# Folding the decode rows of differential attention in the turn of the weights instead of after the loop

## The chip, the cores and the metric

The kernel runs on one core of a Trainium2 chip. The metric is the device time in microseconds of one execution, as the median of several; lower is better. The core's engines are TensorE (PE; its weight loads are PEld), VectorE (DVE), ScalarE (ACT), GpSimd (POOL) and SyncE (SP), which run their own instruction streams and wait for one another by semaphores.

## The reference, cut to what matters

One inference step of a two-layer decoder, for a prompt of 256 tokens and a sample group of 8 sequences with 8 new tokens each. The sample group attends to 1024 cached keys per sequence, which lie in 8 pages of 128. Layer 0 uses differential attention: each of 8 heads has two components, each with its own softmax, and the second is subtracted with a learned factor before the product with V. The result is normalised per head.

```python
def one(blk):
    bq, bpos = blk
    mask = k_pos[None, :] <= bpos[:, None]
    s = jnp.einsum('bqhcd,bkhcd->bhcqk', bq, k).astype(F32) * (HD_A ** -0.5)
    p = jax.nn.softmax(jnp.where(mask, s, -jnp.inf), axis=-1)
    a = p[:, :, 0] - lam * p[:, :, 1]
    return jnp.einsum('bhqk,bkhe->bqhe', a.astype(v.dtype), v)
...
of = of * lax.rsqrt(jnp.mean(of * of, axis=-1, keepdims=True) + RMS_EPS) * subln.astype(F32) * (1.0 - lam_init)
y = of.astype(x.dtype).reshape(b, n, H_A * 2 * HD_A) @ w_out
```

Around it stand projections, a mixture of 16 experts per layer, and in layer 1 a sparse attention chosen by an indexer. All is float32.

## The kernel before

The kernel is written by hand: every engine has its own order of instructions, and named semaphores tie them. SyncE loads everything large (pages, weights) into a ring of six slots, each load behind a wait for the use of what it overwrites.

The change lies in layer 0's attention. A loop over the eight sequences (`batch_a` on TensorE, ScalarE and VectorE, two sequences per round, `par` being 0 or 1) does for each sequence:

1. For each of 8 pages TensorE turns the keys with eight transposes (L782), ScalarE (L1430) and VectorE (L1912) copy them out of PSUM, and TensorE multiplies them with the queries of the sequence (L795). Between the pages the stages of one head of the prompt's attention are woven in (L723, L734, L746, L754; on VectorE L1843 to L1863). The scores of 128 rows (16 head components by 8 queries) and 1088 keys stand in PSUM.
2. VectorE takes the row maximum (L1917, L1921, L1922), and ScalarE the exponential of all 1088 columns into PR, with the row sums (L1506, `exp_done0`).
3. VectorE computes the reciprocal of the sums (L1926) and multiplies it with a sign column (L1927): 1 for the rows of the first component, minus lambda for those of the second. This is RC.
4. TensorE transposes the 128 x 1088 exponentials in nine pieces (L824) into three PSUM banks, ScalarE copies them to AT (L1430, `at0_evac`), and TensorE multiplies them with V (L834): 9 key blocks by 4 groups of 32 rows.
5. VectorE multiplies the result with RC on its way out of PSUM into OR (L1929, `o0_evac`).

The two components of a head are still in different rows then. After the loop four matmuls with the constant matrix `fold` (L846) add the rows of the two components of each head, into PSUM banks 4 to 7. ScalarE squares the prompt's outputs (from QKV) and the folded sample outputs (from PSUM, L1525), VectorE sums the squares (L1944), ScalarE takes the root (L1528), and VectorE normalises into QKV and OR (L1947, L1951). TensorE turns them (L666, L855) for the output projection (L888).

A transpose on TensorE is an instruction of its own form with the identity as one operand. In the trace it is one weight load and one matmul record; an fp32 matmul that is no transpose is two of each.

Of the kernel before, what the change touches and what calls it, by code (L numbers as in the profile page):

```python
# [25 lines left out]
ALU = mybir.AluOpType  # L26
ACT = mybir.ActivationFunctionType
AX = mybir.AxisListType

D = 1024  # L30
P = 128
KD = D // P
SEQ = 256
DB, DQ = 8, 8
# [24 lines left out]
AT_BANK = (7, 0, 1)  # L59
# [156 lines left out]
def build(nc, x_prompt, x_sample, cache_a_k, cache_a_v, cache_b_k, cache_b_v, cache_b_kidx, page_table,  # L216
# [5 lines left out]
    with ExitStack() as ctx:  # L222
# [5 lines left out]
        def S(name):  # L228

            base = stage_of(name)[0]  # L230
            if base not in sems:
                sems[base] = ctx.enter_context(nc.semaphore(base))
            return sems[base]

        def at(name, value):

            base, layer = stage_of(name)
            return S(name), value + (PER_LAYER[base] if layer else 0)
# [4 lines left out]
        QKV = sb("QKV", [P, 3, A_IN])  # L243
        KT = sb("KT", [P, KD, TOK])
        QB = sb("QB", [P, 2048])
        PR = sb("PR", [P, NK])
        KP = sb("KP", [P, 2048])
        OR = sb("OR", [P, 2048])
        SM = sb("SM", [P, 2, 512])
# [6 lines left out]
        PS = ctx.enter_context(nc.psum_tensor("PS", [P, 8, 512], F32))  # L256
        PSF = PS[:, :, :].rearrange("p b n -> p (b n)")

        def cst(name, rows=P):
            a, n = CONST[name]  # L260
            return C[0:rows, a:a + n]

        ident = cst("ident")
# [15 lines left out]
        SQUARES = (KP[:, 0:D], KP[:, D:2 * D], QB[:, 0:D], QB[:, D:2 * D])  # L279
# [11 lines left out]
        RELU = SPARE[:, 1600:2624]  # L291
        TURN_A, TURN_B = SPARE[:, 2624:2944], SPARE[:, 2944:3264]
        QCUR = SM[:, :, 0:256].rearrange("p u (h r) -> p u h r", h=HA)
        SMF = SM[:, :, :].rearrange("p u n -> p (u n)")
        GATE_MSG = SM[:, :, :]
        OB = SMF.rearrange("p (b u d) -> p b u d", b=DB, u=2)
# [9 lines left out]
        NMAX, SUMS, RC = small[:, 8:16], small[:, 16:24], small[:, 24:32]  # L306
        SUBLN, SGN, NLAM = small[:, 0:1], small[:, 1:2], small[:, 2:3]
        RMS = small[:, 32:64]
# [342 lines left out]
        def _(pe):  # L651
# [117 lines left out]
            for k in range(KD):  # L769
                ins = pe.transpose(PS[:, 0, k * NS:(k + 1) * NS], QKV[0:NS, 2, k * 128:(k + 1) * 128], ident[0:NS, 0:NS])  # L770
# [28 lines left out]
            def batch_a(b, par, i):  # L799
                stages = prompt_stages(0, b)  # L800
                for j in range(NPAGE + 1):
                    if j < NPAGE:
                        page_turn(b, j)
                    if j >= 1:
                        page_scores(b, par, j - 1)
                    if j < 5:
                        stages[j]()
                pe.wait_ge(*at("o0_evac", b + 1))
                for half in range(2):
                    for t in range(4):  # L810
                        h = 2 * t + half
                        ins = pe.matmul(PS[32 * t:32 * t + 32, 6, 0:NS], QCUR[:, par, h, :], KT[:, h, SEQ:TOK],
                                        start=(half == 0), stop=(half == 1))
                ins.then_inc(S("score0_mm"), 1)
                stages[5]()
                stages[6]()
                pe.wait_ge(*at("po0", b * 2 + 2))
                pe.wait_ge(*at("exp_done0", b + 2))
                for u in range(3):

                    for j in range(4 * u, min(4 * u + 4, 9)):
                        keys = min(128, NK - 128 * j)
                        c0 = (j % 4) * 128
                        ins = pe.transpose(PS[0:keys, AT_BANK[u], c0:c0 + 128], PR[:, 128 * j:128 * j + keys], ident)  # L824
                    ins.then_inc(S("at0_mm"), 1)
                pe.wait_ge(v_landed[par], i * 128 + 128)
                for j in range(NPAGE + 1):
                    keys = min(128, NK - 128 * j)
                    if j in (0, 4):
                        pe.wait_ge(*at("at0_evac", b * 3 + (1 if j == 0 else 3)))  # L830
                    for t in range(4):
                        v = vpage[:, par * NPAGE + j, 256 * t:256 * t + 256] if j < NPAGE else \
                            QKV[0:NS, 2, 2 * D + 256 * t:2 * D + 256 * t + 256]
                        ins = pe.matmul(PS[32 * t:32 * t + 32, 6, 256:512], AT[0:keys, j, 32 * t:32 * t + 32], v,  # L834
                                        start=(j == 0), stop=(j == NPAGE))
                ins.then_inc(S("pv0_mm"), 1)
# [4 lines left out]
                batch_a(i * 2 + 1, 1, i)  # L841


            for u in range(4):
                pe.wait_ge(*at("o0_evac", DB + 1 if u >= 2 else 2 * u + 3))
                pe.matmul(PS[:, 4 + u, :], cst("fold"), OR[:, 512 * u:512 * u + 512], start=True, stop=True)\  # L846
                  .then_inc(S("folded_mm"), 1)
            pe.wait_ge(*at("page_turn0_evac", 8 * DB + 2))
            pe.wait_ge(*at("kt_evac_dve", 8 * DB + 2))
            transposed(0, "outputs", lambda t, k: QKV[:, t, 128 * k:128 * k + 128],  # L850
# [1 line left out]
            for u in range(4):  # L852
                pe.wait_ge(*at("or_normed", 3 + u // 2))
                for j in range(4):
                    ins = pe.transpose(PS[:, 4 + u, j * 128:j * 128 + 128],  # L855
                                       OR[:, (4 * u + j) * 128:(4 * u + j + 1) * 128], ident)
# [530 lines left out]
            for t in range(2):  # L1387
                for g in range(KVB):
                    ins = pe.transpose(PS[:, t, g * 128:g * 128 + 128],
                                       QKV[:, t, DUP_K + g * 128:DUP_K + g * 128 + 128], ident)  # L1390
# [37 lines left out]
        def _(act):  # L1428
# [92 lines left out]

            act.wait_ge(*at("score0_mm", 9 * DB + 1))
            for t in range(4):
                act.wait_ge(*(at("po0", 16) if t < 2 else at("folded_mm", 2 * t - 2)))
                act.activation(SQUARES[t], QKV[:, t, 0:D] if t < 2 else PSF[:, D * t:D * t + D], ACT.Square)\  # L1525
                   .then_inc(S("exp_or_root"), 1)
            act.wait_ge(*at("sums", 5))
            act.activation(RMS[:, 0:32], RMS[:, 0:32], ACT.Sqrt, bias=cst("eps"), scale=1.0 / 128)\  # L1528
# [253 lines left out]
            for u in range(2):  # L1782
                act.wait_ge(*at("so_t1_mm", u + 1))
                for hp in range(2):
                    src = PS[64 * hp:64 * hp + 64, 4 + u, :].rearrange("p (b h c q) -> p b h c q", b=4, h=8, c=2)[:, :, :, hp, :]
                    for bb in range(4):
                        b = 4 * u + bb
# [11 lines left out]
        def _(ve):  # L1799
            chain = {"name": "vector_chain", "n": 0, "i": None, "per": 0}  # L1800

            def link(ins):

                chain["n"] += 1
                ins.then_inc(S(chain["name"]), 1)
                ve.wait_ge(*at(chain["name"], chain["n"] if chain["i"] is None else
                               chain["i"] * chain["per"] + chain["n"]))
# [94 lines left out]
            def batch_a(b, par):  # L1902
                scores, weights, outputs = prompt_stages(0, b)
                stages = {1: lambda: scores(0), 2: lambda: (weights(0), scores(1)), 3: lambda: weights(1),
                          4: lambda: outputs(0)}
                ve.tensor_copy(QCUR[:, par].rearrange("p h r -> p (h r)"), QB[:, bass.ds(b * 256, 256)])\
                  .then_inc(S("qcur"), 1)
                ve.tensor_copy(PSM[0], QKV[:, 0:2, bass.ds(b * 128, 128)]).then_inc(S("qchunk"), 1)
                for j in range(NPAGE):
                    ve.wait_ge(*at("page_turn0_mm", b * 16 + (2 * j + 2)))  # L1910
                    ve.wait_ge(*at("score0_mm", b * 9 + (max(j - 1, 0) + 1)))
                    ve.tensor_copy(KPG[:, j % 2, 4:8, :], PS[:, (2 * j + 1) % 4, :].rearrange("p (k n) -> p k n", k=4))\  # L1912
                      .then_inc(S("kt_evac_dve"), 1)
                    if j in stages:
                        stages[j]()
                ve.wait_ge(*at("score0_mm", b * 9 + 5))
                link(ve.tensor_reduce(small[:, 4:5], PS[:, 4, :], AX.X, ALU.max))  # L1917
                ve.wait_ge(*at("score0_mm", b * 9 + 10))
                a0 = CONST["newmask"][0]
                link(ve.tensor_tensor(PS[:, 6, 0:NS], PS[:, 6, 0:NS], C[:, bass.ds(b * NS + a0, NS)], ALU.add))  # L1920
                link(ve.tensor_reduce(small[:, 5:6], PSF[:, 2560:2048 + NK], AX.X, ALU.max))  # L1921
                ve.tensor_scalar(NMAX[:, par:par + 1], small[:, 4:5], small[:, 5:6], -SCALE, ALU.max, ALU.mult)\  # L1922
                  .then_inc(S("row_max0"), 1)
                outputs(1)
                ve.wait_ge(*at("exp_done0", b + 2))
                link(ve.reciprocal(RC[:, par:par + 1], SUMS[:, par:par + 1]))  # L1926
                link(ve.tensor_tensor(RC[:, par:par + 1], RC[:, par:par + 1], SGN, ALU.mult))  # L1927
                ve.wait_ge(*at("pv0_mm", b + 1))
                ve.tensor_scalar(OR[:, bass.ds(b * 256, 256)], PS[:, 6, 256:512], RC[:, par:par + 1], None, ALU.mult)\  # L1929
                  .then_inc(S("o0_evac"), 1)  # L1930

            ve.wait_ge(*at("places_zeroed", 128))
            ve.sem_inc(S("kt_evac_dve"), 2)
# [13 lines left out]
            link(ve.reciprocal(RMS[:, 0:32], RMS[:, 0:32]))  # L1947
            for t in range(4):
                o = (QKV[:, t, 0:D] if t < 2 else OR[:, D * (t - 2):D * (t - 1)]).rearrange("p (h d) -> p h d", h=8)
                x = o if t < 2 else PSF[:, D * t:D * t + D].rearrange("p (h d) -> p h d", h=8)  # L1950
                ve.tensor_tensor(o, x, RMS[:, 8 * t:8 * t + 8].unsqueeze(2).to_broadcast([P, 8, 128]), ALU.mult)\  # L1951
                  .then_inc(S("or_normed"), 1)
            ve.wait_ge(*at("or_normed", 4))

# [404 lines left out]
```

## Time and profile before

| | |
|---|---|
| median of 3 runs | 1394.7 us (1391.77 to 1396.19) |
| profiled execution, its own time | 1394.7 us |
| its span, first to last instruction | 1393.0 us |
| mean granted TensorE clock | 0.951 of full |
| TensorE busy | 1234.1 us, 89% |
| VectorE busy | 481.5 us, 35% |
| ScalarE busy | 348.6 us, 25% |
| attention over cached pages, layer 0 | about 128 to 332 us of the span |

The profile records when each instruction ran on its engine, which event ended an engine's idle time, and what clock TensorE was granted. A matmul's record is longer than the distance to the next one, since matmuls are pipelined; what a further one costs is read from a group's total. Busy shares are means over stages of different kind, so the rows below are from the stage around the change.

### The profile page before, as it was taken

What the parts mean: (1) busy time and instruction counts of PE and PEld (TensorE: products, weight loads), DVE (VectorE), ACT (ScalarE), POOL (GpSimd) and SP (SyncE); (2) the same over time, 40 slices, a digit from 0 to 9 for tenths busy, and PEclk for the clock granted to TensorE, in tenths of its full rate; (3) what the DMA queues carried; (4) which work ended last, traced back from release to release, by engine and by line L of the source; (5) the groups of instructions that cost most, each with busy time, mean ns of one, the idle gap of its engine ahead of it and who ended that gap; (6) DMA issues with size and microseconds to landing.
All of it is one profiled execution on the core that took longest, in us unless ns stands there. A gap on an engine that the chain in (4) does not pass through costs nothing.

```text
span 1393.0 us, 21343 instructions
## 1 busy us (share of the span) xinstructions
PE 1234.1 (89%) x7387; PEld 626.8 (45%) x7388; DVE 481.5 (35%) x1039; ACT 348.6 (25%) x761; POOL 89.4 (6%) x155
## 2 busy tenths in 40 slices
PE   8999898897969999988799992999978999988885
PEld 3445666665533333333355451566453333333232
DVE  1012545445341011111560966444252111111154
ACT  1112334434012112111133141555311111211111
POOL 1000000000100000000422241000100000000010
PEclk9999999999979999999899995999988999999988
DMA  9864879867349899999745101436744989999731
GB/s 346 345 240 146 344 299 349 347 264 276 131 170 378 308 380 404 404 401 401 254 141 190 46 26 56 119 118 208 261 181 173 393 295 402 406 403 400 296 119 38
DMA packets 144225, 364.32 MB, mean 262 GB/s; under 512 B 14832, under 2 KB 31248, under 8 KB 138784
## 3 DMA queue, kind: packets, MB, share of 16 engines
q1 hardware_dynamic: 134128, 327.74, 63.0%
q0 software_dynamic: 7344, 26.83, 5.5%
q10 hardware_dynamic: 2688, 8.91, 1.7%
q8 instruction: 36, 0.59, 0.2%
q14 instruction: 29, 0.24, 0.1%
HBM read 341.48 MB, written 21.97 MB: 261 GB/s over the span
## 4 chain that ended last, share of the span: by engine, by line
PE 70%; SPq 9%; DVE 9%; DMA 5%; issue 4%; ACT 3%; POOL 0%; DVEq 0%; ACTq 0%; POOLq 0%
PE PS L975 11%; SPq L419 8%; PE PS L699 6%; PE PS L996 6%; PE PS L1173 5%; PE PS L1130 5%; PE PS L888 5%; PE PS L919 5%; DMA ring<-in_moe_w_up 3%; PE PS L782 3%; PE PS L834 3%; PE PS L795 2%; PE PS L734 2%; PE PS L681 2%; PE PS L1380 1%
## 5 line engine op out<-in xcount | busy, mean ns | idle before, releaser
L975 PE MATMUL PS<-ring,QKV 128*64 128x512 f32 (+1 forms) x512 | 227.9, 593 | 22.4 <-DMA ring<-in_moe_w_up 18.6
L978 PE MATMUL PS<-ring,QKV 128*64 128x512 f32 (+1 forms) x512 | 228.0, 594 | 0.0
L1430 ACT ACTIVATE QKV<-PS 128x512 f32<-128x512 f32 (+4 forms) x180 | 94.9, 527 | 375.4 <-PE PS L996 106.1
L975 PEld LDWEIGHTS PS<-ring,QKV 128*64 128x64 f32 (+1 forms) x512 | 70.4, 140 | 165.2 <-issue 157.6
L996 PE MATMUL PS<-ring,QKV 128*64 128x512 f32 (+1 forms) x512 | 123.8, 598 | 0.2
L919 PE MATMUL PS<-X,QKV 128*64 128x512 f32 x432 | 104.5, 619 | 3.1 <-DVE QKV L2117 3.1
L2126 DVE TENSOR_TENSOR QKV<-QKV,PS 64x512 f32<-64x512 f32 (+1 forms) x32 | 21.7, 679 | 229.8 <-ACT QKV L1580 229.8
L1430 ACT ACTIVATE KP<-PS 128x512 f32<-128x512 f32 (+1 forms) x112 | 64.3, 580 | 114.5 <-PE PS L782 84.3
L699 PE MATMUL PS<-ring,XT 128*128 128x512 f32 (+1 forms) x320 | 87.7, 489 | 0.0
L2131 DVE COPY QKV<-PS 64x512 f32<-64x512 f32 (+1 forms) x32 | 22.2, 693 | 186.4 <-PE PS L996 186.4
L1130 PE MATMUL PS<-ring,XT 128*64 128x256 f32 (+1 forms) x256 | 75.7, 520 | 3.8 <-ACT XT L1430 3.8
L1580 ACT ACTIVATE QKV<-PS 64x512 f32<-64x512 f32 (+1 forms) x32 | 18.9, 591 | 238.2 <-PE PS L978 238.2
L1173 PE MATMUL PS<-ring,XT 128*64 128x256 f32 (+3 forms) x320 | 77.0, 446 | 1.5 <-DVE QB L2252 1.5
L1430 ACT ACTIVATE XT<-PS 128x512 f32<-128x512 f32 (+4 forms) x136 | 54.1, 443 | 90.0 <-PE PS L666 56.2
L978 PEld LDWEIGHTS PS<-ring,QKV 128*64 128x64 f32 (+1 forms) x512 | 70.5, 140 | 7.7 <-issue 7.7
L888 PE MATMUL PS<-ring,XT 128*128 128x512 f32 (+1 forms) x256 | 70.1, 488 | 2.8 <-issue 2.8
L782 PE MATMUL PS<-C,ring 128*128 128x128 f32 x512 | 69.2, 279 | 2.4 <-ACTq L1516 2.4
L996 PEld LDWEIGHTS PS<-ring,QKV 128*64 128x64 f32 (+1 forms) x512 | 37.7, 140 | 63.8 <-issue 63.8
L919 PEld LDWEIGHTS PS<-X,QKV 128*64 128x64 f32 x432 | 33.5, 142 | 64.9 <-issue 61.6
L782 PEld LDWEIGHTS PS<-C,ring 128*128 128x128 f32 x512 | 58.5, 143 | 9.4 <-issue 6.1
L699 PEld LDWEIGHTS PS<-ring,XT 128*128 128x128 f32 (+1 forms) x320 | 41.0, 163 | 46.7 <-issue 41.6
L1173 PEld LDWEIGHTS PS<-ring,XT 128*64 128x64 f32 (+1 forms) x320 | 38.3, 166 | 36.6 <-issue 29.8
(316 smaller groups left out, 1455.7 us busy)
## 6 DMA issues: line engine op xcount, KB each, us to landing
ring<-in_moe_w_gate SPq DMA_DIRECT2D x64, 1024.0 KB, 14.1
ring<-in_moe_w_up SPq DMA_DIRECT2D x64, 1024.0 KB, 14.3
ring<-in_moe_w_down SPq DMA_DIRECT2D x32, 2048.0 KB, 15.6
ring<-in_cache_a_k SPq DMA_DIRECT2D x64, 512.0 KB, 6.8
ring<-in_cache_a_v SPq DMA_DIRECT2D x64, 512.0 KB, 7.5
ring<-in_a_w_in SPq DMA_DIRECT2D x5, 2048.0 KB, 24.1
places<-OR POOLq DMA_DIRECT2D x8, 1024.0 KB, 17.0
ring<-in_ple_gate_w SPq DMA_DIRECT2D x4, 2048.0 KB, 17.1
```

Of the source, the lines that this page charges most:

```text
L419: sp.dma_start(ring[:, s, 2048 * half:2048 * half + 2048].rearrange("p (k n) -> p k n", k=4), w[layer, bass.ds(e, 1)].rearrange("a (k p) n ...
L699: ins = pe.matmul(PS[p0:p1, banks[u % 4], 0:c1 - c0], XT[:, k, t0:t0 + rows], wt[:, k, c0:c1], start=(k == 0), stop=(k == KD - 1))
L782: ins = pe.transpose(PS[:, (2 * j + half) % 4, k * 128:(k + 1) * 128], kpage[:, j, (4 * half + k) * 128:(4 * half + k + 1) * 128], ident)
L834: ins = pe.matmul(PS[32 * t:32 * t + 32, 6, 256:512], AT[0:keys, j, 32 * t:32 * t + 32], v, start=(j == 0), stop=(j == NPAGE))
L888: ins = pe.matmul(PS[p0:p1, 4 + u % 4, 0:c1 - c0], XT[:, k, t0:t0 + rows], w[:, k, c0:c1], start=(k == 0), stop=(k == KD - 1))
L919: ins = pe.matmul(PS[64 * half:64 * half + 64, bank, :], SEL[:, par, t, places:places + 64], X[:, t, 512 * half:512 * half + 512], start=( ...
L975: ins = pe.matmul(PS[0:m, 0, :], XE[:, k, 0:m], wg[:, k, :], start=(k == 0), stop=(k == KD - 1))
L978: ins = pe.matmul(PS[p1:p1 + m, 1, :], XE[:, k, 0:m], wu[:, k, :], start=(k == 0), stop=(k == KD - 1))
L996: ins = pe.matmul(PS[p1 * half:p1 * half + m, 6 + half, :], MHT[:, 0, k, 0:m], wd[:, k, 512 * half:512 * half + 512], start=(k == 0), stop ...
L1130: ins = pe.matmul(PS[p0:p1, 6 - j, 0:c1 - c0], XT[:, k, t0:t0 + rows], wg[:, k, c0:c1], start=(k == 0), stop=(k == KD - 1))
L1173: ins = pe.matmul(PS[p0:p1, B_BANK[n], 0:c1 - c0], XT[:, k, t0:t0 + rows], wt[:, k, c0:c1], start=(k == 0), stop=(k == KD - 1))
L1430: ins = act.activation(dst, src, ACT.Copy) if scale is None else \
```

## The change

The sign and the reciprocal are no longer applied to the result but to the fold matrix: VectorE writes `FOLD[:, par, :]`, which is `fold` with each row multiplied with RC, before the product with V. TensorE turns the exponentials with this matrix in place of the identity, as plain matmuls, and waits for it (`fold_ready`) in place of the exponential. AT then holds the weights of the two components already added. The result is copied out of PSUM, the four matmuls after the loop are gone, and the squares and the norm read OR.

```diff
+        FOLD = SM[:, :, 256:384]
...
                 pe.wait_ge(*at("po0", b * 2 + 2))
-                pe.wait_ge(*at("exp_done0", b + 2))
+                pe.wait_ge(*at("fold_ready", b + 1))
...
-                        ins = pe.transpose(PS[0:keys, AT_BANK[u], c0:c0 + 128], PR[:, 128 * j:128 * j + keys], ident)
+                        ins = pe.matmul(PS[0:keys, AT_BANK[u], c0:c0 + 128], PR[:, 128 * j:128 * j + keys],
+                                        FOLD[:, par, :], start=True, stop=True)
...
-            for u in range(4):
-                pe.wait_ge(*at("o0_evac", DB + 1 if u >= 2 else 2 * u + 3))
-                pe.matmul(PS[:, 4 + u, :], cst("fold"), OR[:, 512 * u:512 * u + 512], start=True, stop=True)\
-                  .then_inc(S("folded_mm"), 1)
...
-                act.wait_ge(*(at("po0", 16) if t < 2 else at("folded_mm", 2 * t - 2)))
-                act.activation(SQUARES[t], QKV[:, t, 0:D] if t < 2 else PSF[:, D * t:D * t + D], ACT.Square)\
+                act.wait_ge(*(at("po0", 16) if t < 2 else at("o0_evac", DB + 1)))
+                act.activation(SQUARES[t], QKV[:, t, 0:D] if t < 2 else OR[:, D * (t - 2):D * (t - 1)], ACT.Square)\
...
+                ve.tensor_scalar(FOLD[:, par, :], cst("fold"), RC[:, par:par + 1], None, ALU.mult)\
+                  .then_inc(S("fold_ready"), 1)
                 ve.wait_ge(*at("pv0_mm", b + 1))
-                ve.tensor_scalar(OR[:, bass.ds(b * 256, 256)], PS[:, 6, 256:512], RC[:, par:par + 1], None, ALU.mult)\
-                  .then_inc(S("o0_evac"), 1)
+                ve.tensor_copy(OR[:, bass.ds(b * 256, 256)], PS[:, 6, 256:512]).then_inc(S("o0_evac"), 1)
...
-                x = o if t < 2 else PSF[:, D * t:D * t + D].rearrange("p (h d) -> p h d", h=8)
-                ve.tensor_tensor(o, x, RMS[:, 8 * t:8 * t + 8].unsqueeze(2).to_broadcast([P, 8, 128]), ALU.mult)\
+                ve.tensor_tensor(o, o, RMS[:, 8 * t:8 * t + 8].unsqueeze(2).to_broadcast([P, 8, 128]), ALU.mult)\
```

## Rows read from the trace of the kernel before

**Rows 1.** The page's first part: TensorE's busy time, share, instructions.
```profile
PE 1234.1 (89%) x7387; PEld 626.8 (45%) x7388; DVE 481.5 (35%) x1039; ACT 348.6 (25%) x761; POOL 89.4 (6%) x155
```

**Rows 2.** Stretches: length, busy time per engine, PEclk, DMA share, GB/s.
```profile
174.13:199.06 24.93, 21.79 (x309) 15.90 (x309) 13.02 (x32) 10.31 (x25) 0.00 (x0) 1.00 0.89 337
199.06:225.12 26.06, 23.32 (x308) 16.67 (x309) 13.01 (x32) 10.42 (x25) 0.00 (x0) 0.93 0.81 318
```

**Rows 3.** Waits from 140 to 332 us: total, times, longest, in us.
```profile
PE PS L824 <- ACT PR L1506: 10.1, 8, 1.3
...
SPq L392 <- PE PS L782: 69.1, 25, 10.8
```

**Rows 4.** Timeline of a full-clock batch: start us, length us, engine, line.
```profile
173.88 0.19 ACT L1506 ACTIVATION_READ_ACCUMULATOR PR<-PS,small 128x1 f32 x1
174.11 0.16 DVE L1926 RECIPROCAL small<-small 128x1 f32<-128x1 f32 x1 [0.80 <-ACT PR L1506]
...
174.13 1.20 PE L824 MATMUL PS<-C,PR 128*128 128x128 f32 x9 [1.27 <-ACT PR L1506]
174.31 0.16 DVE L1927 TENSOR_TENSOR small<-small 128x1 f32<-128x1 f32 x1
174.82 1.24 ACT L1430 ACTIVATE XT<-PS 128x512 f32<-128x512 f32 x3 [0.75 <-PE PS L824]
...
175.47 3.66 PE L834 MATMUL PS<-ring,XT 128*32 128x256 f32 x64
...
179.93 0.48 DVE L1929 TENSOR_SCALAR OR<-PS,small 128x256 f32 x1 [5.46 <-PE PS L834]
...
180.73 0.29 DVE L1908 COPY XT<-QKV 128x256 f32 x1
...
181.07 0.44 PE L723 MATMUL PS<-C,XT 128*128 128x128 f32 x2 [0.35 <-DVE XT L1908]
```

**Rows 5.** Timeline of the tail after the eighth batch.
```profile
332.45 3.70 PE L846 MATMUL PS<-OR,C 128*128 128x512 f32 x8
...
332.74 0.48 DVE L1929 TENSOR_SCALAR OR<-PS,small 128x256 f32 x1 [5.46 <-PE PS L834]
...
333.14 2.33 DVE L1944 TENSOR_REDUCE small<-KP 128x8 f32<-128x1024 f32 x2
...
336.18 1.02 ACT L1525 ACTIVATE QB<-PS 128x1024 f32<-128x1024 f32 x1 [0.69 <-PE PS L846]
...
337.24 1.22 DVE L1944 TENSOR_REDUCE small<-QB 128x8 f32<-128x1024 f32 x1 [0.50 <-ACT QB L1525]
...
340.63 3.64 PE L666 MATMUL PS<-C,QKV 128*128 128x128 f32 x16 [4.49 <-DVE QKV L1951]
...
344.07 2.88 PE L855 MATMUL PS<-C,OR 128*128 128x128 f32 x16
```

**Rows 6.** Timeline, other instructions of the same forms in the batch.
```profile
172.15 0.71 PE L754 MATMUL PS<-QKV,G 128*128 x4 [0.47 <-ACT G L1430]
...
183.64 0.42 DVE L1843 SCALAR_TENSOR_TENSOR XT<-PS,C 128x256 f32<-128x256 f32 x1 [0.52 <-PE PS L734]
...
185.54 0.17 DVE L1851 RECIPROCAL small<-small 128x2 f32<-128x2 f32 x1 [0.26 <-ACT XT L1476]
...
185.94 0.29 DVE L1855 TENSOR_SCALAR XT<-XT,small 128x128 f32<-128x128 f32 x1
...
189.25 0.49 PE L754 MATMUL PS<-QKV,G 128*128 x2
```

**Rows 7.** Timeline of TensorE, the turn in a batch of the longer kind.
```profile
199.06 2.04 PE L824 MATMUL PS<-C,PR 128*128 128x128 f32 x9 [1.25 <-ACT PR L1506]
```

**Rows 8.** Short stretches, columns as in rows 2: the granted clock.
```profile
342.70:345.90 3.20, 3.20 (x17) 3.20 (x16) 1.18 (x2) 2.48 (x5) 0.00 (x0) 0.50 1.18 438
346.10:349.40 3.30, 2.64 (x13) 1.48 (x12) 0.00 (x0) 1.39 (x6) 0.00 (x0) 1.00 1.00 428
...
199.30:202.60 3.30, 3.30 (x25) 2.12 (x27) 0.10 (x1) 1.35 (x3) 0.00 (x0) 0.50 1.03 410
```

## The prediction, made before the change was built

> **What bounds the kernel now.** I read the page's busy times first: TensorE is busy 89% of the span and no other engine over 35% [rows 1]. That is a mean over stages, so the next question was what paces the stage that the change touches, the eight batches of paged attention in layer 0 (128 to 332 us). I cut the span from one first turn of the weights (L824) to the next, seven times. Four batches take 26.03 to 26.08 us and three 24.84 to 24.93 us; the long ones show a granted clock of 0.93 to 0.94, the short ones 1.00. One of each kind stands in [rows 2]. So a batch has a length that repeats to 0.1 us, and one stretch at half clock in it costs 1.15 us.
>
> The waits of this stage say who paces it. SyncE's page loads wait 69.1 us for TensorE's page turns, and no wait of TensorE in the stage is put down to a DMA [rows 3]. The loop is a hand-written order over TensorE, ScalarE and VectorE; the transfers follow it. TensorE's largest single wait is the one the change edits: 10.1 us over eight batches, before L824, for ScalarE's exponential [rows 3].
>
> Then the timeline of one full-clock batch [rows 4]. ScalarE reads out its accumulated sum at 173.88; at 174.11 VectorE starts the reciprocal and at 174.13 TensorE starts its nine transposes. ScalarE's three evacuations begin at 174.82, after the fourth transpose, and TensorE's product with V starts at 175.47, which is 1.34 us after the first transpose, when the first evacuation has landed. From there the product runs 3.66 us and more without a wait. VectorE has nothing to do between the sign product (174.31) and the evacuation of the result at 179.93.
>
> Last, the tail after the eighth batch [rows 5]: the fold (L846), two squares on ScalarE, sums on VectorE, a square root, and the turns of layer 0's output.
>
> **The change, part by part.**
>
> *The wait before the turn.* TensorE now waits for a scaled fold matrix, not for the exponential. VectorE must finish reciprocal, sign product and a new 128x128 tensor_scalar with a scalar from SBUF. The same trio stands elsewhere in the batch: reciprocal at 185.54, tensor_scalar of 128x128 at 185.94 for 0.29 us [rows 6], so 0.69 us from first start to last end. From VectorE's end to TensorE's start the trace has 0.05 us (L1908 starts at 180.73 and its 0.29 us end at 181.02; L723 starts at 181.07) [rows 4]. TensorE starts 0.74 us after the reciprocal does, where it now starts 0.02 us after it: +0.72 us a batch, 8 x 0.72 = **+5.8 us**. Nothing hides it: TensorE takes its instructions in order, and behind this wait stand the product with V and the next batch's page turns, on which ScalarE, VectorE and SyncE's next page loads wait in turn. Bounds: 0.5 us (an addition that costs only the 0.29 and a start) to 0.9 us, so 4 to 7 us.
>
> *The turn itself.* Nine transposes become nine fp32 matmuls with the same shapes. A transpose is one record; a plain fp32 matmul is two. L754's two matmuls are four records in 0.71 us and its single one is two records in 0.49 us [rows 6], so a further record costs 0.11 us; L824's nine records take 1.20 us [rows 4], of which some 0.27 is the last one's own length, so also some 0.11 each. Eighteen records: 0.49 + 16 x 0.11 = 2.25 us to the last end. Of these the last 0.27 are that record's own length, and the next instruction starts 0.11 after its start: 2.25 - 0.27 + 0.11 = 2.1 us from first turn to product. Is the evacuation still what the product waits for? The eighth record's start is at about 0.9, its result at 1.2, ScalarE's first copy takes some 0.6 (the three together 1.24 [rows 4]) and TensorE sees it 0.05 later, near 1.84: before 2.1. TensorE's own records now set the start. The third evacuation would land near 2.95 and is wanted only at the product's middle (2.1 + 1.6). So +0.76 us a batch (2.10 - 1.34), 8 x 0.76 = **+6.1 us**. Had the extra records been only added to the old time the bound is 9 x 0.11 = 1.0 a batch, 8 us; had the evacuation hidden all but what it already shadows, 0.5 a batch (1.84 - 1.34), 4 us.
>
> The rows on plain matmuls of this shape thus make one twice a transpose [rows 6]. The Trainium skill (TensorE: Matmul & The Clock Gate, Terms) says that on trn2 the transpose mode is four times faster for FP32. By that rule the estimate would be 4 x 0.11 = 0.44 us a matmul, another 1.8 us a batch and some 14.5 us in all; I go by the rows.
>
> *The evacuation of the result.* L1929 multiplies 128x256 from PSUM in 0.48 us [rows 4]; it becomes a copy. The cheapest row of that shape from PSUM is 0.42 us (L1843) [rows 6]. VectorE's next two copies and TensorE's L723, which sat idle before it, follow directly [rows 4], so 0.06 us a batch comes back: 7 x 0.06 = **-0.4 us** (0 to -0.6).
>
> *The fold at the end.* Eight records, 3.70 us of TensorE [rows 5], go. But their product is not what ends last. After: VectorE's copy ends near 333.16, ScalarE's squares of OR, now from SBUF, run 333.2 to 335.3. VectorE's four sums of some 1.17 each then follow one another from about 333.1: the last ends near 337.75, where it ended at 338.46 before (337.24 + 1.22) [rows 5]. So the cover of the removed work was VectorE's own four sums and the gain is **-0.8 us**, of 3.7 removed. If the sums were free, the squares would end at 335.3 and the gain would be -1.9: that is the lower bound; the upper is 0. The norm (L1951) reads SBUF for PSUM; I count nothing for that.
>
> *The clock.* TensorE's idle time before the turn grows from 1.27 to 2.0 us. Before, four of eight batches ran into a stretch at 0.50 right behind this gap; the turn then takes 2.04 us and not 1.20 [rows 7]. A longer gap before the work makes such stretches likelier, and the work that they hit is longer and no longer shadowed by an evacuation. One costs between 1.15 (the difference of [rows 2]) and 1.65 us (half of a stretch of 3.3 us wholly busy at 0.50 [rows 8]). I take six batches of eight at 1.5: 9.0 - 4 x 1.15 = **+4.4 us**. Bounds: none at all, -4.6; all eight at 1.65, +8.6.
>
> *Other queues.* SyncE's first expert loads wait for the last product with V, ScalarE and VectorE for TensorE; each is later by what the batches add. They cover nothing of it: the loads run ahead only until the ring is full, and the stream starts again when TensorE has used the first expert.
>
> Sum: 5.8 + 6.1 - 0.4 - 0.8 + 4.4 = **+15.1 us**. The profiled execution took 1394.7 us with a span of 1393.0, and 1394.7 is also the median of three. Forecast 1409.8, say 1410 us.
>
> **Rivals.**
>
> *A. As worked out*, some batches more at half clock: 1405 to 1415 us. 72%.
>
> *B. The clock relents.* After the gap TensorE does twice the records, which may hold the clock up, and no batch shows a stretch at 0.50. That gives 5.8 + 6.1 - 1.2 - 4.6 = +6.1, 1401 us. The trace speaks against transposes being what lets the clock fall: from 340.6 on, at 0.50, TensorE does nothing but transposes (L666, L855) [rows 5], and from 346.1 its granted clock is 1.00 [rows 8]. 10%. This is the mechanism for which the Trainium skill (TensorE: Matmul & The Clock Gate, Part 4) gives a rule: transpose mode doesn't count as busy for the clock gate in the same way. By that rule plain matmuls in their place would bring case B; the trace does not bear it out.
>
> *C. Worse than that.* Every batch hit, some twice, or the scaled fold slower than the trio: 11.9 - 1.2 + 8.6 and up to 5 more, 1414 to 1420 us. 10%.
>
> *D. The transfers pace the batch*, and what is added is taken out of slack, the end's saving stays: 1394.7 - 1.2 = 1393.5 us, or with fewer half-clock stretches 1389. For it: the batch moves 337 GB/s [rows 2], near what this kernel reaches elsewhere (410 to 438) [rows 8]. Against it: TensorE waits for no DMA in the stage, SyncE waits for TensorE [rows 3]. It decides only if of the 11.9 us more than 8 were absorbed. 4%.
>
> *E. The turn at four times.* Each plain matmul costs as much as four transposes, 0.44 us: nine 3.9 us, 1.8 us a batch above A, 1424 us. Against it stand the records of L754 [rows 6]. 2%. It is what the rule on the transpose mode in the Trainium skill (TensorE: Matmul & The Clock Gate, Terms) would give.
>
> The remaining 2% are shadows that I don't see, within 0.3%.
>
> **How the numbers follow.** A measurement tells this kernel from no change at about 0.3%, 4.2 us. A, B, C and E lie above that (94%), though the lowest of B would come near it; D splits into same and faster. Faster 0.02, same 0.05, slower 0.93. The range runs from B's value to the middle of C, leaving out D, half of C, E and a part of B: 1401 to 1417, with A's own 1405 to 1415 inside.
>
> **What the changed profile would show.** L824 with 144 records and not 72, starting 0.7 us later behind the exponential's read-out, released by VectorE; the product 2.1 us after the turn's start at full clock; the full-clock batch at 26.3 to 26.5 us; no L846, and the first sum of the tail directly behind the copy; the square root less than 1 us earlier relative to the last product. The forecast fails if full-clock batches stay under 25.5 us, if a record of the new matmul costs other than 0.11 us, or if the count of batches with a stretch at 0.50 is four or fewer.

## The result and the profile after

The changed kernel takes 1416.7 us, 22.0 us more than before (1394.6 us, four runs). The ratio is 1.0157, with an interval of [1.0135, 1.0180]. One of its four runs was disturbed (1878.8 us) and is left out of the ratio; the others are 1415.3 to 1417.5 us. The forecast was 1410 us, in a range of 1401 to 1417 us.

The interval allows 1413 to 1420 us, so it reaches beyond the upper end of that range.

The page of the changed kernel: TensorE's busy time grew by 12.4 us (an instruction at half clock counts longer in it), while its share fell from 89% to 88% (before: [rows 1]). So less than the whole 21.5 us of longer span is TensorE at work.

```profile
PE 1246.5 (88%) x7451; PEld 642.7 (45%) x7452; DVE 483.2 (34%) x1047; ACT 350.0 (25%) x761; POOL 90.0 (6%) x155
```

The changed kernel cut from turn to turn as in [rows 2]; five of seven stretches (length, busy times, granted clock, DMA share, GB/s).

```profile
149.47:177.28 27.81, 24.33 (x317) 18.46 (x318) 13.23 (x32) 10.44 (x25) 0.00 (x0) 0.93 0.77 299
177.28:206.69 29.41, 25.66 (x318) 18.90 (x318) 13.24 (x32) 10.55 (x25) 0.00 (x0) 0.90 0.75 284
...
234.65:262.72 28.07, 24.41 (x318) 18.53 (x318) 13.32 (x32) 10.43 (x25) 0.00 (x0) 0.94 0.80 307
262.72:289.08 26.36, 22.89 (x317) 17.00 (x318) 13.23 (x32) 10.43 (x25) 0.00 (x0) 1.00 0.80 311
...
317.23:346.36 29.13, 25.65 (x318) 18.89 (x318) 13.23 (x32) 10.55 (x25) 0.00 (x0) 0.90 0.28 105
```

One batch of seven keeps the full clock, at 26.36 us; all others, and the eighth, fell to half clock for a stretch, and two of them for longer (0.90). Before it was four of eight. A batch with such a stretch is called hit below, one without it clean. The waits of the stage (140 to 354 us) show who releases the turn now: VectorE, with 16.5 us in eight waits. It was ScalarE, 10.1 us [rows 3].

```profile
PE PS L825 <- DVE SM L1926: 16.5, 8, 2.1
```

The timeline of the full-clock batch, beside [rows 4] (start us, length us, engine, line):

```profile
261.67 0.19 ACT L1504 ACTIVATION_READ_ACCUMULATOR PR<-PS,small 128x1 f32 x1
261.89 0.16 DVE L1924 RECIPROCAL small<-small 128x1 f32<-128x1 f32 x1 [0.79 <-ACT PR L1504]
262.09 0.16 DVE L1925 TENSOR_TENSOR small<-small 128x1 f32<-128x1 f32 x1
262.28 0.28 DVE L1926 TENSOR_SCALAR SM<-C,small 128x128 f32<-128x128 f32 x1
...
262.72 2.39 PE L825 MATMUL PS<-SM,PR 128*128 128x128 f32 x18 [2.06 <-DVE SM L1926]
263.88 0.60 ACT L1428 ACTIVATE XT<-PS 128x512 f32<-128x512 f32 x1 [2.02 <-PE PS L825]
264.77 0.75 ACT L1428 ACTIVATE XT<-PS 128x512 f32<-128x512 f32 x2 [0.30 <-PE PS L825]
265.03 3.23 PE L836 MATMUL PS<-ring,XT 128*32 128x256 f32 x56
...
269.19 1.09 PE L783 MATMUL PS<-C,ring 128*128 128x128 f32 x8
269.41 0.42 DVE L1929 COPY OR<-PS 128x256 f32 x1 [6.84 <-PE PS L836]
...
270.29 0.44 PE L724 MATMUL PS<-C,XT 128*128 128x128 f32 x2
```

From the read-out to the turn it is 1.05 us, where [rows 4] have 0.25. Turn to product is 2.31 us, where it was 1.34, and ScalarE's first evacuation is done at 264.48, half a microsecond before the product: TensorE's own records set its start. A batch at half clock (TensorE alone), beside [rows 7]:

```profile
177.28 4.37 PE L825 MATMUL PS<-SM,PR 128*128 128x128 f32 x18 [2.06 <-DVE SM L1926]
181.59 0.66 PE L836 MATMUL PS<-ring,XT 128*32 128x256 f32 x4
```

The tail, beside [rows 5]:

```profile
353.81 0.64 PE L836 MATMUL PS<-QKV,XT 64*32 64x256 f32 x8
...
354.60 0.42 DVE L1929 COPY OR<-PS 128x256 f32 x1 [8.39 <-PE PS L836]
...
354.94 2.33 DVE L1943 TENSOR_REDUCE small<-KP 128x8 f32<-128x1024 f32 x2
355.06 2.00 ACT L1523 ACTIVATE QB<-OR 128x1024 f32<-128x1024 f32 x2 [2.70 <-DVE OR L1929]
...
357.19 2.33 DVE L1943 TENSOR_REDUCE small<-QB 128x8 f32<-128x1024 f32 x2
...
359.56 0.32 ACT L1526 ACTIVATE small<-small,C 128x32 f32<-128x32 f32 x1 [1.20 <-DVE small L1943]
...
361.67 3.65 PE L667 MATMUL PS<-C,QKV 128*128 128x128 f32 x16 [7.23 <-DVE QKV L1949]
```

VectorE's four sums follow its copy without a gap, and ScalarE's squares are done (357.06) before the third sum begins: the removed matmuls had been covered by the sums. From the last product's end to the output's turns it is 7.22 us, where it was 8.11.

Where the span's 21.5 us went: 0.6 ahead of the loop; 21.3 between the first page turn and the end of the last product (204.98 us before, 226.28 after); -0.9 in the tail; 0.2 from the output's turns to the projection, and 0.3 in all that follows.

### The profile page after: what moved, and what is told of

Its sections match the earlier page's. It is cut to its first block, busy times and chain, and to the rows that moved or that the text cites. A ratio compares the mean times of both kernels' runs of the same rounds, so it can differ in the third digit from the quotient of the medians.

```text
span 1414.5 us, 21479 instructions
## 1 busy us (share of the span) xinstructions
PE 1246.5 (88%) x7451; PEld 642.7 (45%) x7452; DVE 483.2 (34%) x1047; ACT 350.0 (25%) x761; POOL 90.0 (6%) x155
## 4 chain that ended last, share of the span: by engine, by line
PE 70%; DVE 9%; SPq 9%; DMA 5%; issue 4%; ACT 2%; POOL 0%; DVEq 0%; ACTq 0%; POOLq 0%
PE PS L973 11%; SPq L420 8%; PE PS L700 6%; PE PS L994 6%; PE PS L1171 5%; PE PS L1128 5%; PE PS L886 5%; PE PS L917 5%; PE PS L783 3%; DMA ring<-in_moe_w_up 3%; PE PS L836 2%; PE PS L825 2%; PE PS L796 2%; PE PS L735 2%; PE PS L682 2%
## 5 line engine op out<-in xcount | busy, mean ns | idle before, releaser
L783 PE MATMUL PS<-C,ring 128*128 128x128 f32 x512 | 69.1, 279 | 2.4 <-ACTq L1514 2.4
L783 PEld LDWEIGHTS PS<-C,ring 128*128 128x128 f32 x512 | 58.2, 143 | 9.4 <-issue 6.1
```

What stands on the lines that cost most here:

```text
L783: ins = pe.transpose(PS[:, (2 * j + half) % 4, k * 128:(k + 1) * 128], kpage[:, j, (4 * half + k) * 128:(4 * half + k + 1) * 128], ident)
```

## The experiments

Each was run beside the kernel before, of which the median was 1393.8 us for the first four, 1394.5 for the next four and 1394.2 for the last.

### The wait alone

```diff
-                pe.wait_ge(*at("exp_done0", b + 2))
+                pe.wait_ge(*at("fold_ready", b + 1))
...
                 link(ve.tensor_tensor(RC[:, par:par + 1], RC[:, par:par + 1], SGN, ALU.mult))
+                ve.tensor_scalar(FOLD[:, par, :], cst("fold"), RC[:, par:par + 1], None, ALU.mult)\
+                  .then_inc(S("fold_ready"), 1)
```

> The kernel before with the longer wait alone: VectorE writes the scaled fold matrix, TensorE waits for it, but still transposes with the identity, and the result is scaled and folded as before (the matrix is used by nobody). My account (wait and turn add up, and the longer idle gap before the turn is what brings more stretches at half clock): the full-clock batch grows from 24.9 to 25.6 us (+0.72), six or more of eight batches meet a stretch at 0.50 where four did, and the time is 1394.6 + 5.8 + 3 or more = 1403 to 1406 us. Rival (the gap does nothing to the clock, it is the doubled turn that brings the stretches): four batches with a stretch, 1400 to 1401 us.

Measured: 1406.2 us, ratio 1.0084 [1.0052, 1.0115]. Two batches, the turn that begins the first, and the prompt's first matmul (L724) behind the product in both, for the second with the page turn ahead of it (L783):

```profile
175.02:200.66 25.64, 21.76 (x308) 15.90 (x309) 13.30 (x32) 10.31 (x25) 0.00 (x0) 1.00 0.86 324
200.66:227.49 26.83, 23.28 (x308) 16.79 (x309) 13.30 (x32) 10.42 (x25) 0.00 (x0) 0.94 0.80 315
...
175.02 1.17 PE L825 MATMUL PS<-C,PR 128*128 128x128 f32 x9 [2.07 <-DVE SM L1929]
...
181.87 0.44 PE L724 MATMUL PS<-C,XT 128*128 128x128 f32 x2 [0.29 <-DVE XT L1909]
...
207.53 1.09 PE L783 MATMUL PS<-C,ring 128*128 128x128 f32 x8
...
208.70 0.44 PE L724 MATMUL PS<-C,XT 128*128 128x128 f32 x2
```

The full-clock batch, the second of the loop, is 0.71 us longer than the same one before (24.93 [rows 2]). TensorE's work is the same, 21.8 us busy. The idle gap before the turn grew from 1.27 to 2.07 us, by 0.80, and 0.09 of it came back: 0.03 us between turn and product, and 0.06 us in the idle time before L724, which is 0.29 us where it was 0.35 [rows 4]. Seven of eight batches now meet a stretch at half clock, where four did. So the longer gap alone brings more stretches, and the rival's four batches are out. It is the trace that decides this: one of the four runs took 1400.6 us, the rival's time, the others 1405.6 to 1409.6 us.

### The turn's form alone

```diff
-                        ins = pe.transpose(PS[0:keys, AT_BANK[u], c0:c0 + 128], PR[:, 128 * j:128 * j + keys], ident)
+                        ins = pe.matmul(PS[0:keys, AT_BANK[u], c0:c0 + 128], PR[:, 128 * j:128 * j + keys],
+                                        ident, start=True, stop=True)
```

> The kernel before with the turn's form alone: nine plain matmuls with the identity, waiting for the exponential as before, nothing else changed. My account: the full-clock batch grows from 24.9 to 25.6 us (+0.76: the turn 2.1 to 2.4 us long with TensorE's own records ahead of the product), the number of batches with a stretch at 0.50 stays near four as the gap is unchanged, each costing 1.6 in place of 1.15 us, and the time is 1394.6 + 6.1 + 1.8 = 1402 to 1403 us. Rival (the doubled turn brings the stretches): seven batches, 1407 us.

Measured: 1400.7 us, ratio 1.0056 [1.0035, 1.0076]. Two batches, and the turn that begins the second:

```profile
175.07:202.62 27.55, 24.55 (x318) 18.64 (x318) 13.02 (x32) 10.43 (x25) 0.00 (x0) 0.94 0.81 307
202.62:228.28 25.66, 22.93 (x318) 17.02 (x318) 13.02 (x32) 10.42 (x25) 0.00 (x0) 1.00 0.83 324
...
202.62 2.42 PE L824 MATMUL PS<-C,PR 128*128 128x128 f32 x18 [1.25 <-ACT PR L1507]
204.96 1.29 PE L835 MATMUL PS<-ring,XT 128*32 128x256 f32 x20
```

The time is 1 to 2 us below my own figure and far from the rival's. With the gap unchanged (1.25) three of eight batches meet a stretch (the first, the second and the eighth), one fewer than before, and those cost 1.5 to 1.7 us. The form of the turn does not bring them. Its own price is above what I had: turn to product takes 2.34 us. The clean batches are 25.66 and 25.85 us in turn; the fillers below show which lengths of the kernel before they are to be compared with.

### The tail alone

```diff
-            for u in range(4):
-                pe.wait_ge(*at("o0_evac", DB + 1 if u >= 2 else 2 * u + 3))
-                pe.matmul(PS[:, 4 + u, :], cst("fold"), OR[:, 512 * u:512 * u + 512], start=True, stop=True)\
-                  .then_inc(S("folded_mm"), 1)
...
-                act.activation(SQUARES[t], QKV[:, t, 0:D] if t < 2 else PSF[:, D * t:D * t + D], ACT.Square)\
+                act.activation(SQUARES[t], QKV[:, t, 0:D] if t < 2 else OR[:, D * (t - 2):D * (t - 1)], ACT.Square)\
...
```

> The kernel before without the four matmuls of the fold after the loop; squares and norm read OR, so the two components of a head are not added (that part of the computation is left out). The batches are untouched. My account (VectorE's four sums cover the fold): the turns of the output start 7.2 to 7.3 us after the last product with V where it was 8.1, and the time is 0.8 to 0.9 us less, 1393.8 us. Rival (the fold's 3.7 us are all on the path): 1391 us.

Measured: 1385.6 us, ratio 0.9944 [0.9927, 0.9960]: 8.2 us less, where I had expected 0.8. The tail itself did as expected: the output's turns start 7.36 us after the last product. The rest came from elsewhere. Without the fold the activations differ, and so do the experts' counts. The third product of layer 1's experts in this run, and after the dots the same line in the kernel before (lengths min/median/max, first and last start, forms):

```profile
L992 PE MATMUL PS<-ring,QKV x256: 592/592/643, 1068.6 to 1304.5; 128*64 128x512 f32 x128
```

```profile
L996 PE MATMUL PS<-ring,QKV x256: 592/592/667, 1068.8 to 1313.7; 128*64 128x512 f32 x120, 128*128 128x512 f32 x8
```

The kernel before has one expert in layer 1 with over 64 tokens (the records of 128*128), this run has none. Layer 1's output projection begins at 992.2 us in this run and at 992.3 before, and what follows is 9.2 us shorter. As a measurement of the tail the run's total is void; the old tail below repeats it with all activations unchanged.

### The changed kernel with its gap filled

```diff
+                for _ in range(8):
+                    pe.matmul(PS[:, 2, 0:128], ident, ident, start=True, stop=True)
                 pe.wait_ge(*at("po0", b * 2 + 2))
                 pe.wait_ge(*at("fold_ready", b + 1))
```

> The changed kernel with eight matmuls more in each batch, of the identity with itself into a PSUM bank that nobody reads, put where TensorE idles ahead of the turn (some 1.9 us of work in the 2.07 us). If the gap is what brings the stretches at half clock, all but one or none of the batches take 26.4 us, TensorE's turns all run at 0.11 us a record, and the time falls by some 12 us, to 1404 to 1406 us, in spite of more work. Rival (the stretches have another cause, the turn or where a batch begins): as many as now, and 1416 us or above.

Measured: 1402.6 us, ratio to the kernel before 1.0065 [1.0048, 1.0082], 14 us below the changed kernel with 64 matmuls more, and a little below what was expected. Two batches, the filler, and the turn behind it:

```profile
173.37:200.01 26.64, 24.68 (x333) 18.80 (x334) 13.26 (x32) 10.43 (x25) 0.00 (x0) 1.00 0.84 322
200.01:226.38 26.37, 24.68 (x333) 18.81 (x334) 13.24 (x32) 10.43 (x25) 0.00 (x0) 1.00 0.83 318
...
197.79 1.95 PE L819 MATMUL PS<-C 128*128 128x128 f32 x16
200.01 2.38 PE L827 MATMUL PS<-SM,PR 128*128 128x128 f32 x18 [0.28 <-DVE SM L1928]
```

From the first turn to the end of the last product the clock is never below full. The turn starts no later for the filler; the idle time ahead of it is 0.28 us in place of 2.07.

### The kernel before with its gap filled, by matmuls and by transposes

```diff
+                for _ in range(5):
+                    pe.matmul(PS[:, 2, 0:128], ident, ident, start=True, stop=True)
                 pe.wait_ge(*at("po0", b * 2 + 2))
                 pe.wait_ge(*at("exp_done0", b + 2))
```

> The kernel before with five plain matmuls more in each batch, of the identity with itself into a PSUM bank that nobody reads, put into TensorE's idle time ahead of the turn (1.2 us of work in the 1.27 us). My account (the gap brings the stretches at half clock): no batch at half clock, seven intervals of 24.8 to 24.9 us, and four stretches of 1.15 us less: 1390 us, a version that is faster than the kernel before. Rival (the filler delays the turn by as much as it saves, or stretches stay): 1393 to 1396 us.

Measured: 1390.6 us, ratio 0.9975 [0.9965, 0.9986].

```profile
170.84:195.77 24.93, 22.90 (x319) 17.03 (x319) 13.01 (x32) 10.31 (x25) 0.00 (x0) 1.00 0.87 338
195.77:220.42 24.65, 22.89 (x318) 17.02 (x318) 13.00 (x32) 10.31 (x25) 0.00 (x0) 1.00 0.89 336
...
169.42 1.28 PE L818 MATMUL PS<-C 128*128 128x128 f32 x10
170.84 1.20 PE L826 MATMUL PS<-C,PR 128*128 128x128 f32 x9
```

The second kernel has ten transposes there:

```diff
+                for _ in range(10):
+                    pe.transpose(PS[:, 2, 0:128], ident, ident)
                 pe.wait_ge(*at("po0", b * 2 + 2))
```

> The same as the filler of plain matmuls in the kernel before, but with ten transposes of the identity (1.1 us). The two differ only in the kind of work in the gap. If transposes hold the clock as plain matmuls do, no batch meets a stretch at 0.50 and the time is that of the other filler, 1390 us. If transposes do not count for the clock, the four stretches stay, and it is 1394 to 1395 us.

Measured: 1390.9 us, ratio 0.9971 [0.9959, 0.9983].

```profile
172.48:197.41 24.93, 22.88 (x319) 16.95 (x319) 13.01 (x32) 10.32 (x25) 0.00 (x0) 1.00 0.87 336
197.41:222.07 24.66, 22.87 (x318) 16.95 (x319) 13.00 (x32) 10.32 (x25) 0.00 (x0) 1.00 0.88 340
```

Both hold the clock in all eight batches, and take the same time. They also show what the trace of the kernel before could not: its clean batches alternate between 24.66 us and 24.85 to 24.93 us (the two batches of a loop round), and all four hit ones were of the shorter kind. A stretch at half clock had cost 26.06 - 24.66 = 1.40 us, not 1.15.

With this base the parts separate, if the two batches of a round are kept apart. The turn's form costs 1.00 us in either (25.66 - 24.66 in the first, 25.85 - 24.85 in the second). The wait costs 25.64 - 24.93 = 0.71 us in the second. In the first it costs more: the run with the wait alone has no first batch clear of half clock, but its gap is 0.80 us longer, its turn to product 0.03 us shorter, and L783 to L724 takes 208.70 - 207.53 = 1.17 us, as in the kernel before, so nothing more comes back and the wait costs 0.77 us. In the changed kernel that last distance is 270.29 - 269.19 = 1.10 us: the copy gives back 0.07 us there, and 0.01 us in the second batch of a round. All three together are 26.37 - 24.66 = 1.71 us, and 0.77 + 1.00 - 0.07 is 1.70.

### The changed kernel with the old tail

```diff
+            for u in range(4):
+                pe.wait_ge(*at("o0_evac", DB + 1 if u >= 2 else 2 * u + 3))
+                pe.matmul(PS[:, 4 + u, :], ident, OR[:, 512 * u:512 * u + 512], start=True, stop=True)\
+                  .then_inc(S("folded_mm"), 1)
...
```

> The changed kernel with the tail of the kernel before: four matmuls after the loop, with the identity in place of the fold matrix, into PSUM banks 4 to 7; squares and norm read these. All outputs are as before and so is every expert's count. My account (VectorE's four sums cover all but 0.9 us): the output's turns start 8.1 us after the last product with V where it is 7.2 in the changed kernel, 1417.5 us. Rival (all 3.7 us are on the path, as the 8 us that the run without the fold gained could suggest): 1420 us or more.

Measured: 1418.9 us, ratio 1.0172 [1.0146, 1.0197], an interval that also holds the changed kernel. The tail of this run:

```profile
356.08 3.70 PE L848 MATMUL PS<-OR,C 128*128 128x512 f32 x8
364.26 3.65 PE L667 MATMUL PS<-C,QKV 128*128 128x128 f32 x16 [4.49 <-DVE QKV L1954]
```

Last product to output's turns takes 8.11 us again, so the removed tail is worth 0.9 us (8.11 - 7.22). The total alone could not tell this from 3.7: in this run all eight batches were hit, three of them for longer, though the loop is the changed kernel's own. The number of hits moves from run to run by more than the tail is worth.

### One VectorE operation less before the turn

```diff
             link(ve.scalar_tensor_tensor(SGN, cst("c1"), NLAM, cst("c0"), ALU.mult, ALU.add))
+            link(ve.tensor_scalar(SIGNED_FOLD, cst("fold"), SGN, None, ALU.mult))
...
-                link(ve.tensor_tensor(RC[:, par:par + 1], RC[:, par:par + 1], SGN, ALU.mult))
-                ve.tensor_scalar(FOLD[:, par, :], cst("fold"), RC[:, par:par + 1], None, ALU.mult)\
+                ve.tensor_scalar(FOLD[:, par, :], SIGNED_FOLD, RC[:, par:par + 1], None, ALU.mult)\
```

> The changed kernel with the sign column multiplied into the fold matrix once, ahead of the loop, so that VectorE does a reciprocal and one scaling where it did three operations. My account: the turn starts 0.2 us earlier, the full-clock batch takes 26.15 us, the idle gap is 1.87 us; 1.6 us less from the wait alone, and between 0 and 4 us more from fewer stretches: 1411 to 1415 us. Rival (the gap's length does not matter to the clock between 1.9 and 2.1 us and seven batches are still hit): 1415 us.

Measured: 1409.6 us, ratio 1.0107 [1.0082, 1.0132], 7 us below the changed kernel for 1.6 us less waiting.

```profile
257.44:283.62 26.18, 22.90 (x318) 17.03 (x318) 13.07 (x31) 10.43 (x25) 0.00 (x0) 1.00 0.84 328
...
257.44 2.39 PE L826 MATMUL PS<-SM,PR 128*128 128x128 f32 x18 [1.87 <-DVE SM L1927]
```

The full-clock batch is 0.18 us shorter, as expected. Six of eight batches were hit, one of them for longer; 7 us is more than I had allowed for. So a short change of the gap moved the time by more than its own length. That it does so by fewer stretches is not shown: six hits against seven is no more than the step from seven to eight between two runs of the same loop above, and the rival (the gap's length does not matter to the clock between 1.9 and 2.1 us) stays open.

### More idle places filled

```diff
+            for _ in range(16):
+                pe.matmul(PS[:, 2, 0:128], ident, ident, start=True, stop=True)
             transposed(0, "outputs", lambda t, k: QKV[:, t, 128 * k:128 * k + 128],
...
+                for _ in range(12):
+                    pe.matmul(PS[:, 7, 0:128], ident, ident, start=True, stop=True)
                 pe.wait_ge(*at(f"mask_ready{layer}", 1))
```

> The kernel before with the five filler matmuls a batch and more of them in two other idle places of TensorE: sixteen between the fold after the loop and the turns of the output (3.6 us of 4.5 idle), and twelve ahead of the expert positions in each layer (2.7 us at full clock, 5.3 at half, of 5.7 idle). If idle time lets the clock fall wherever it lies, the output's turns run at 0.11 us a record and the routing's half-clock stretch of 20.5 us becomes shorter: 2 to 6 us below the filler of the batches alone, 1385 to 1389 us. Rival (these gaps are too long to be held, or the filler runs at half clock and delays what follows): 1390 to 1393 us.

Measured: 1385.8 us, ratio 0.9940 [0.9923, 0.9957], the fastest version that computes everything. The output's turns and four stretches around layer 0's routing:

```profile
333.79 2.23 PE L666 MATMUL PS<-C,QKV 128*128 128x128 f32 x16 [0.83 <-DVE QKV L1957]
...
379.80:390.00 10.20, 7.44 (x45) 6.66 (x45) 6.42 (x23) 3.01 (x6) 1.05 (x2) 0.50 0.89 362
390.20:396.60 6.40, 3.02 (x25) 2.45 (x25) 5.24 (x29) 0.00 (x0) 0.54 (x1) 1.00 0.00 2
...
397.00:400.20 3.20, 3.20 (x10) 0.75 (x6) 1.02 (x6) 0.00 (x0) 0.00 (x0) 0.50 0.19 74
...
403.90:407.10 3.20, 3.20 (x10) 1.19 (x8) 0.00 (x0) 0.00 (x0) 0.00 (x0) 0.50 0.01 3
```

The kernel before has this stretch at 0.50 for 20.5 us:

```profile
390.40:410.90 20.50, 11.35 (x48) 6.36 (x48) 11.86 (x58) 3.13 (x7) 1.61 (x3) 0.50 0.37 145
```

The turns of the output take 2.23 us, where they took 3.64 [rows 5], and the half-clock stretch of the routing was cut from 20.5 to 10.2 us; but two short ones follow it, at 397 and 404 us, of which the kernel before has none. The places were filled together, so what each is worth is not told apart.

## Why the prediction was right or wrong, point by point

The direction held, the mechanisms of wait, turn, copy and tail held in the main, and the time lies just inside the range. That it does is in part luck: the change cost 22.0 us where 15.1 were forecast, and the same loop with three long stretches at half clock gave 1418.9 us in the run with the old tail. Two terms of the sum were too small, the clock above all and then the turn.

| term | predicted | measured |
|---|---|---|
| the wait | +5.8 | 5 x 0.77 + 3 x 0.71 = +6.0 (the eighth batch has no L724 behind it) |
| the turn | +6.1 | 8 x 1.00 = +8.0 |
| the copy | -0.4 | 4 x -0.07 + 3 x -0.01 = -0.3 |
| the clock | +4.4 | +7.6 |
| the tail | -0.8 | -0.9 |
| anything else | 0 | +1.1 |
| sum | +15.1 | +21.5 |

**The wait** came out within 0.2 us, by two small errors that nearly cancel. The trio of other rows (0.69 us from first start to last end) is here 261.89 to 262.56, 0.67, but TensorE starts 0.83 after the reciprocal where 0.74 was forecast, so the gap grew by 0.80 and not by 0.72. And "nothing hides it" was not quite so: 0.03 us comes back in every batch, and 0.06 more in the second of a round.

**The turn** was mis-sized by 0.24 us a batch, 1.9 us in all. The price of a record at 0.11 us holds for sixteen of them, but the two of the last block, of 64 keys, start 0.20 and 0.16 us apart in the trace, so the eighteen take 2.39 us and not 2.25, and the product comes 2.31 us after the first and not 2.10. What makes these two slower was not tried. The upper bound that I had worked out beside it, 8 us, is what came, but by luck: it added the new records to the old time, in which the evacuation ends the wait, and in the trace the evacuation is done half a microsecond before the product starts.

**The copy** takes 0.42 us as forecast, and gives 0.07 us back in the first batch of a round. In the second it gives 0.01, where the wait itself had already brought L724 forward by 0.06.

**The clock** was the step with the largest error. With the gap filled the seven clean batches of the changed kernel add to 185.2 us (26.37 and some 26.6 in turn); without it they are 196.9 us; the eighth batch, 8.09 us from its turn to the product's end in place of 6.55 with the gap filled, adds 1.5: 13.2 us for seven hit batches. For the kernel before it is 178.85 - 173.3 = 5.6 us (four clean ones of 24.66 and three of 24.87). The difference is +7.6. I had counted six hits at 1.5 against four at 1.15. There are seven, two of them long, at 1.9 us on average; and the old ones cost 1.40 each, as I had compared a hit batch of one kind with a clean one of the other. That the longer gap makes more of them was right, and the run with the wait alone shows it, as do the filled gaps from the other side. Which batches are hit, and which for longer, no run explains. The sign "the full-clock batch at 26.3 to 26.5 us" came true at 26.36 by luck: this batch is the shorter kind and grew by 1.70 us where 1.42 was forecast.

**The tail** was right: VectorE's sums had covered 2.8 of the 3.7 us removed. The ends that the prediction gives for the last sum, 338.46 and 337.75, make 0.7 us and not 0.8; measured are 0.9.

**Anything else** was put at nothing and is 1.1 us: 0.6 ahead of the loop, 0.5 behind the output's turns. No run gives the cause.

**The rivals.** B (the clock relents with plain matmuls in the turn) is out: seven batches hit. The Trainium skill's sentence on transpose mode and the clock gate (TensorE: Matmul & The Clock Gate, Part 4) is not what the runs show: ten transposes held the clock as five matmuls did, 1390.9 and 1390.6 us, with no batch below full clock. D (the transfers pace the batch) is out: the batches took all but 0.1 us of each added cost. E (a plain matmul as four transposes) is out: two records of 0.11 us. The likeliest case, A, missed by 2 us at its upper end (1415); what came is C (1414 to 1420): nearly every batch hit, two of them for longer. Its 10% were too few: a gap 60% longer brought more stretches and longer ones, and with the doubled turn each costs more.

## What to carry to other kernels

Moving a scale from the result into an operand moves VectorE's work from behind a product, where TensorE did not wait for it, to ahead of it, where everything waits; here nine tenths of that wait were paid, and a removal of 3.7 us of matmuls gave 0.9 because sums on another engine ended last. Count a wait on TensorE twice: for its length, and for the clock that the work behind it may get; a few matmuls that nobody reads in the gap did not delay the work behind them here, and took the second part away. When batches of one loop are compared, compare like with like (first with first of a round), and where an experiment leaves out arithmetic ahead of a data-dependent branch, compare stages and not totals.

## What the runs showed of the hardware

Idle time of 1.27 us before the turn let the granted clock fall to half in four of eight batches (in three of the run with plain matmuls in the turn), 1.87 us in six, 2.07 us in seven, seven and eight (three runs), and 0.28 us or less in none, whether the filler was of plain matmuls or of transposes.

With the gap filled, the stage from first turn to last product became 5.6 us shorter (184.4 to 178.8), but the time fell by only 4 us. In the profiled executions, whose spans differ by 5.0 us, 1.9 us more went ahead of the stage and 1.0 between the output's turns and the projection, and the part from the output projection on was 3.5 us longer (1048.9 against 1045.4), with a further stretch at half clock behind the routing. That the filler causes this is not shown: the run with the wait alone, which has no filler, has such a stretch too and takes 1048.0 us for that part. Why the clock falls there in one kernel and not in the other stays open.
